# Second block of a two-block transformer: attention, projection and norms woven tile by tile, with inverse roots iterated on VectorE

### Which function is being tuned?

```python
h = rms_norm(x, pre_mix_norm)                      # 512 x 1024
q, k, v_a, u, v_s = split(h @ w_in)                # five parts of width 512
q, k = partial_rotary(q, positions), partial_rotary(k, positions)
# 8 heads of 64; causal keys at distance <= 128, every 4th and every 16th key as further patterns
attn = dilated_mixture_attention(q, k, v_a)
u = gelu(u); v = layer_norm(gelu(v_s), ln_gain, ln_bias)
mixed = tril(w_spatial) @ v + b_spatial            # inside chunks of 128 tokens, 8 groups of 64
sgu = u * mixed
y = concat(rms_norm(attn, g1), rms_norm(sgu, g2)) @ w_out
x = x + rms_norm(y, post_mix_norm)
h = rms_norm(x, pre_ffn_norm)
f = (silu(h @ w_gate) * (h @ w_up)) @ w_down       # inner width 2816
out = x + rms_norm(f, post_ffn_norm)
# rms_norm(x, g) = x * rsqrt(mean(x * x) + 1e-6) * g, row by row
```

### Which lines change?

The order of the five input projections becomes gating values, u, q, k, v, and the weights lie in that order. The layer norm, the spatial mixing and the squares of the gating norm are done between these projections. The turns of q and k come after the last projection, beside those of the gating norm. Attention takes the tiles from the last to the first. In the same loop of now 28 steps each tile, once attended, is normed, turned, projected (the gating half of its features first, the attention half a step later, in two banks of their own), normed again, added to the residual and normed for the feed-forward. All four w_out items are held through the loop. In the norms of gating, attention output, y2 and feed-forward input, and in the layer norm, ScalarE's square root and VectorE's reciprocal give way to an iteration on VectorE: a first guess by a shift and a subtraction on the bits, and three steps. The first block and its norms, and the last norm, keep the root.

```diff
-        units2 = [(tile, c) for tile in range(TILES) for c in range(4)]
+        BACKWARD = list(reversed(range(TILES)))
+        units2 = [(tile, c) for tile in BACKWARD for c in range(4)]
+        NORMED, TURNED, PROJECTED, COPIED, ADDED, SCALED, HALVED = (
+            [4 * r + s for r in range(TILES)] for s in (7, 8, 9, 10, 11, 12, 15))
+        STEPS2 = HALVED[-1] + 1
...
...
-        attn_norm = Norm("attn", lambda n: o2[:, n, :], W2, EPS2, "g_out", 0, lambda n: ("o2", 4 * n + 3),
-                         usual_buffers, after=(("attended2",),), dst_after=(("projected",),))
-        post_norm = Norm("post", lambda n: y2[:, n, :], D, EPS2, None, 0, lambda n: ("y2_made", n, 1), usual_buffers,
-                         on_scalar=True)
-        ff_norm = Norm("ff", lambda n: resid[:, n, :], D, EPS2, "g_pre_ffn", 0, lambda n: ("mixed2", n), usual_buffers)
+                         usual_buffers, dst_after=(("projected",),), order=BACKWARD, stat=16, iterated=True)
+        attn_norm = Norm("attn", lambda n: o2[:, n, :], W2, EPS2, "g_out", 0,
+                         lambda n: ("o2", 4 * BACKWARD.index(n) + 3), attn_buffers, dst_after=(("projected",),),
+                         order=BACKWARD, stat=28, iterated=True)
+        post_norm = Norm("post", lambda n: y2[BACKWARD.index(n) % 2], D, EPS2, None, 0, lambda n: ("y2_made", n, 1),
+                         usual_buffers, on_scalar=True, stat=40, iterated=True)
+        ff_norm = Norm("ff", lambda n: resid[:, n, :], D, EPS2, "g_pre_ffn", 0, lambda n: ("mixed2", n), usual_buffers,
...
+                token_major(job, xt, 2, by_tile_ready(pre_norm), lambda tile: (made, *job[1:], tile))
+            token_major_all(("v_gate",), "v_gate_made")
+            token_major_all(("u_gate",), "u_made")
+            token_major_all(("qk", 0), "qk_made")
+            for g in range(8):
+                bank = claim("all", ("spatial", g), ("gated", g))
+                pe.wait_ge(*at("v_normed", TILES - 1))
+                pe.wait_ge(*at("causal"))
+                T.matmul(bank[:, 0:256], w_sp[:, g, :], v_gate[:, :, g * DH:(g + 1) * DH], start=True,
+                         stop=True).then_inc(*up("banks_filled", "spatial", g))
+            mark("banks_filled", "gates_mixed")
+            token_major_all(("qk", 1), "qk_made")
+            token_major_all(("v2",), "v2_made")
+            mark("banks_filled", "projected")
+            turn_norm(gate_norm, BACKWARD[0])
+            turn_norm(gate_norm, BACKWARD[1])
             for which in range(2):
                 for tile in range(TILES):
                     bank = claim("all", ("qk_t", which, tile), ("qk_turned", which, tile))
                         done = T.transpose(bank[:, c * P:(c + 1) * P], qk[:, which, tile, c * P:(c + 1) * P], ident)
                     done.then_inc(*up("banks_filled", "qk_t", which, tile))
             mark("banks_filled", "qk_all_turned")
-            token_major(("u_gate",), xt, 2, by_tile_ready(pre_norm), lambda tile: ("u_made", tile))
-            token_major(("v_gate",), xt, 2, by_tile_ready(pre_norm), lambda tile: ("v_gate_made", tile))
-            mark("banks_filled", "projected")
+            turn_norm(gate_norm, BACKWARD[2])
+            turn_norm(gate_norm, BACKWARD[3])
...
+            held = [take() for _ in range(4)]
+            y2_banks = [None, None]
+            def project_gating(tile):
+                for half in range(2):
+                    n, w = held[2 * half + 1]
+                    wait_item(n)
+                    y2_banks[half] = claim("fill", ("y2", half, tile), ("y2_made", tile, half))
+                    pe.wait_ge(*at(*gate_norm.done(tile)))
+                    for c in range(4):
+                        done = mm3(y2_banks[half], [of_tile(h, 4 + c, tile) for h in xt],
+                                   [h[:, c * 512:(c + 1) * 512] for h in w], c == 0, False)
+                    if tile == BACKWARD[-1]:
+                        done.then_inc(*up("items_used", "item_used", n))
+            def project_attention(tile):
+                for half in range(2):
+                    n, w = held[2 * half]
+                    wait_item(n)
+                    pe.wait_ge(*at(*attn_norm.done(tile)))
+                    for c in range(4):
+                        done = mm3(y2_banks[half], [of_tile(h, c, tile) for h in xt],
+                                   [h[:, c * 512:(c + 1) * 512] for h in w], False, c == 3)
+                    done.then_inc(*up("banks_filled", "y2", half, tile))
+                    if tile == BACKWARD[-1]:
+                        mark("banks_filled", "item_used", n)
+            for s in range(STEPS2):
                 if s < len(units2):
                     scores2(s)
+                if 0 <= s - 3 < len(units2):
+                    values2(s - 3)
                 if 0 <= s - 2 < len(units2):
                     turn_probabilities2(s - 2)
...
-                if s >= 3:
-                    values2(s - 3)
-                if 9 <= s < 13:
...
-            token_major(("y2", 0), xt, 2, lambda c, tile: attn_norm.done(tile), lambda tile: ("y2_made", tile, 0))
-            def turn_post(step):
-                for k, tile in step:
-                    if k == 4:
-                        turn_norm(ff_norm, tile)
-            token_major_by_tile(("y2", 1), xt, 2, lambda c, tile: attn_norm.done(tile), lambda tile: ("y2_made", tile, 1),
-                                turns(6, TILES, 2), turn_post)
+                for r, tile in enumerate(BACKWARD):
+                    if s == HALVED[r]:
+                        turn_norm(ff_norm, tile, "fill")
+                    if s == PROJECTED[r]:
+                        project_attention(tile)
+                    if s == TURNED[r]:
+                        turn_norm(attn_norm, tile, "fill")
+                        project_gating(tile)
...
             act.wait_ge(*at("cosine_angle"))
             A.activation(cos_a[:, :, :], cos_a[:, :, :], ACT.Sin).then_inc(*up("sines", "cosine"))
+            A.dma_start(ln_rows[:, :], ln_rows_src).then_inc(*up("ln_rows_in", "ln_rows_in", by=16))
+            A.dma_start(w_sp[:, :, :], t["w_spatial"]).then_inc(*up("spatial_in", "spatial_in", by=16))
+            split_next()
+            split_next()
+            for tile in range(TILES):
+                A.activation(v_gate[:, tile, :], filled("v_gate", tile), ACT.Gelu,
+                             accum_out=v_mean[:, tile:tile + 1]).then_inc(*up("v_gate_made", "v_gate_made", tile))
+            split_next()
+            split_next()
+            for tile in range(TILES):
+                A.activation(u_gate[:, tile, :], filled("u_gate", tile), ACT.Gelu).then_inc(
+                    *up("u_made", "u_made", tile))
             for which in range(2):
                 split_next()
                 split_next()
                 for tile in range(TILES):
                     A.activation(qk[:, which, tile, :], filled("qk", which, tile), ACT.Copy).then_inc(
                         *up("qk_made", "qk_made", which, tile))
+            norm_scale(gate_norm, BACKWARD[0])
+            norm_scale(gate_norm, BACKWARD[1])
             split_next()
             split_next()
             for tile in range(TILES):
                 A.activation(v2[:, tile, :], filled("v2", tile), ACT.Copy).then_inc(*up("v2_made", "v2_made", tile))
+            norm_high(gate_norm, BACKWARD[0])
+            norm_scale(gate_norm, BACKWARD[2])
+            norm_high(gate_norm, BACKWARD[1])
+            norm_scale(gate_norm, BACKWARD[3])
             for which, dst in ((0, q2t), (1, k2t)):
                 for tile in range(TILES):
                     A.activation(dst[:, :, tile * P:(tile + 1) * P],
                                  filled("qk_t", which, tile).rearrange("p (c t) -> p c t", c=4), ACT.Copy).then_inc(
                         *up("qk_turned", "qk_turned", which, tile))
-            split_next()
-            split_next()
-            for tile in range(TILES):
-                A.activation(u_gate[:, tile, :], filled("u_gate", tile), ACT.Gelu).then_inc(
...
-            def post_step(step):
-                for k, tile in step:
-                    if k == 0:
+                for r, tile in enumerate(BACKWARD):
+                    if s == HALVED[r]:
+                        norm_high(ff_norm, tile)
+                    if s == SCALED[r]:
+                        norm_scale(ff_norm, tile)
+                    if s == COPIED[r]:
+                        for half in range(2):
+                            bank = filled("y2", half, tile)
+                            if r >= 2:
+                                act.wait_ge(*at("mixed2", BACKWARD[r - 2]))
+                            A.activation(y2[r % 2][:, half * 512:(half + 1) * 512], bank, ACT.Copy).then_inc(
+                                *up("y2_made", "y2_made", tile, half))
...
```

(144 more changed lines are left out.)

189 lines of the change are left out of this document (52 added, 137 removed).

### What did one profiled run look like?

How to read it: one execution, slowest core, us unless ns; L and a number is a source line. 1 busy time by engine, 2 the same in 40 slices (tenths; PEclk the granted TensorE clock), 3 DMA queues, 4 the chain that set the end, 5 groups by cost and what they waited for, 6 DMA issues and landing times.

```text
span 2389.9 us, 27222 instructions
## 1 busy us (share of the span) xinstructions
PE 2238.9 (94%) x11009; PEld 1921.3 (80%) x11009; DVE 1501.9 (63%) x2323; ACT 986.9 (41%) x1434; POOL 606.6 (25%) x337
## 2 busy tenths in 40 slices
PE   6999998999899999989999999999899777999998
PEld 4756887889899988978888988888678556888887
DVE  3574345799998988847767777877841734332233
ACT  3453333333348988833333333323333434222322
POOL 1000002335453444414524434444110012000000
PEclk9999999999999999999999999999999768999999
DMA  4101233226358989987888878999422102222222
GB/s 148 54 18 66 98 123 114 72 89 211 115 177 286 346 338 343 344 298 287 324 292 313 322 290 332 370 357 346 180 80 88 36 14 75 98 96 98 97 96 80
DMA packets 127549, 448.63 MB, mean 188 GB/s; under 512 B 9408, under 2 KB 58688, under 8 KB 98752
## 3 DMA queue, kind: packets, MB, share of 16 engines
q1 hardware_dynamic: 31536, 225.46, 26.5%
q0 software_dynamic: 36864, 134.23, 15.5%
q10 hardware_dynamic: 59024, 87.20, 10.2%
HBM read 403.86 MB, written 42.99 MB: 187 GB/s over the span
## 4 chain that ended last, share of the span: by engine, by line
PE 64%; DVE 21%; ACT 9%; DMA 3%; issue 2%; ACTq 0%; POOL 0%; DVEq 0%
PE bank L432 20%; PE bank L434 20%; PE bank L433 20%; ACT hot_w L1163 3%; ACT staged L1178 2%; DVE low L1437 2%; ACT high L924 2%; DVE hot L1786 1%; DMA row_xt_low<-in_u_experts,row_i 1%; DMA raw<-in_v_experts 1%; PE bank L842 1%; DVE top_i L1649 1%; PE bank L584 1%; DVE key_score L1651 1%; DVE top_i L1655 1%
## 5 line engine op out<-in xcount | busy, mean ns | idle before, releaser
L1437 DVE TENSOR_TENSOR low<-raw,high 128x2048 fp32r<-128x2048 f32 x183 | 419.5, 2297 | 540.0 <-ACT high L924 538.6
L432 PE MATMUL bank<-xt_high,high 128*128 128x384 f32 (+1 forms) x1736 | 639.0, 368 | 28.3 <-ACT hidden L1118 11.7
L433 PE MATMUL bank<-xt_low,high 128*128 128x384 f32 (+1 forms) x1736 | 624.9, 360 | 0.0
L434 PE MATMUL bank<-xt_high,low 128*128 128x384 f32 (+1 forms) x1736 | 624.5, 360 | 0.0
L924 ACT ACTIVATE high<-raw 128x2048 fp32r<-128x2048 f32 x211 | 402.7, 1912 | 271.0 <-DMA raw<-in_weights 142.8
L432 PEld LDWEIGHTS bank<-xt_high,high 128*128 128x128 f32 x1736 | 330.1, 190 | 69.5 <-issue 37.0
L434 PEld LDWEIGHTS bank<-xt_high,low 128*128 128x128 f32 x1736 | 329.4, 190 | 28.7
L433 PEld LDWEIGHTS bank<-xt_low,high 128*128 128x128 f32 x1736 | 330.2, 190 | 27.0 <-issue 0.2
L432 PE MATMUL bank<-high,weight_high 128*128 128x512 f32 x768 | 299.1, 389 | 0.6 <-DVE weight_low L1827 0.5
L434 PE MATMUL bank<-high,weight_low 128*128 128x512 f32 x768 | 299.0, 389 | 0.0
L433 PE MATMUL bank<-low,weight_high 128*128 128x512 f32 x768 | 299.0, 389 | 0.0
(11 more groups left out here) (256 smaller groups left out, 3194.8 us busy)
## 6 DMA issues: line engine op xcount, KB each, us to landing
raw<-in_weights SPq DMA_DIRECT2D x83, 1024.0 KB, 4.8
raw<-in_u_tiles SPq DMA_DIRECT2D x64, 1024.0 KB, 6.7
raw<-in_v_experts SPq DMA_DIRECT2D x64, 1024.0 KB, 6.9
expert_gates<-staged ACTq DMA_DIRECT2D x12, 2048.0 KB, 11.3
gate_in<-expert_gates ACTq DMA_DIRECT2D x32, 768.0 KB, 10.6
spilled_hidden<-hidden ACTq DMA_DIRECT2D x20, 768.0 KB, 8.0
hidden<-spilled_hidden ACTq DMA_DIRECT2D x20, 768.0 KB, 8.5
resid<-in_x SPq DMA_DIRECT2D x4, 512.0 KB, 6.5
```

The lines of the kernel that those rows point to most:

```text
L432: T.matmul(o, l[0], r[0], start=first, stop=False)
L433: T.matmul(o, l[0], r[1], start=False, stop=False)
L434: return T.matmul(o, l[1], r[0], start=False, stop=last)
L1437: V.tensor_tensor(low_items[n % RING][:, :], raw_items[n % RING][:, :], high_items[n % RING][:, :].bitcast(F32), ALU.subtract).then_inc(*u ...
```

### How long did it take before?

| | before |
|---|---|
| median of 3 executions | 2392.71 us |
| profiled execution, its own time | 2391.8 us |
| span of the profile | 2389.9 us |
| TensorE busy | 2238.9 us (94%) |
| VectorE busy | 1501.9 us (63%) |
| ScalarE busy | 986.9 us (41%) |
| GpSimd busy | 606.6 us (25%) |
| mean granted TensorE clock | 0.966 |

### What was expected?

No engine is full; programs wait for each other inside single units and norms, and weaving fills waits with projection. 13 + 87 + 45 - 3 = 142 us against 164, 22 saved: 2369 us, range 2349 to 2387.

### Faster or slower?

The edit cost 0.82% of the run time.

The changed kernel took 2413.66 us (median of 7 executions, 2400.33 to 2415.35) against 2392.79 us before (7 executions, 2390.95 to 2394.95): ratio 1.0082, 95% interval 1.007 to 1.0094. It is slower. In a second measurement, beside the experiments, it took 2406.19 us against 2391.51, ratio 1.0058 (1.0032 to 1.0084). The ratios are those on record; they can differ by up to 0.0007 from the quotients of the medians. Its executions spread more than those of before: 2394 to 2418 us over ten, against 2384 to 2399 over thirty-one. The trace of the first measurement is of its shortest execution, 2400.33 us at a mean granted clock of 0.967; the other six took 2413 to 2415 us at 0.959 to 0.962.

The account below looks back on a forecast made before the run.

Parts of the forecast that it names:

- a stretch of 142 us: From the last input projection to the feed-forward products: 13 + 87 + 45 - 3 = 142 us against 164.
- 22 us more: Saving forecast for the woven stretch, 142 us against 164, with some us more if the clock stays up.
- the tail of 45 us: After the 16 units are issued: last tile's attention, norm, projection, post norm and feed-forward norm one after another, 45 us.
- 100 us of TensorE and 90 us of VectorE: Work forecast in the woven stretch: VectorE carries about 90 us, TensorE about 100 at full clock.
- what comes ahead of attention: Before attention, q and k are turned and the fourth w_out item is loaded and split: about 13 us.
- the steps with attention: Woven loop in fixed order until the 16 attention units are issued: estimated at 87 us.
- The gain of 3 us in the dense projections: Dense stretch ends 2 to 3 us earlier, since the turns leave it and the mixing enters; 3 in the sum.
- About 2 us a norm, 24 us for twelve: Iteration in the loop's norms: ten dependent operations of 0.15 us or more, near 2 us each, 24 us for twelve.
- The strongest way to the other side: VectorE's norm work every fourth step stalls attention, TensorE stays at lower clock: 8 us more per round, 2402 us; slower 0.07.
- a little more if the clock stayed up: In the woven stretch, some us saved beyond the 22 us if the clock stays up.

### Why was the prediction wrong?

The prediction was 2369 us, from a stretch of 142 us in place of 164 between the last input projection and the feed-forward products. The stretch took 174 us in the trace, and the kernel 2413.7 us, 1.0082 times before; in a second measurement it took 2406.2 us, 1.0058 times before.

**The main cause.** The inverse roots iterated on VectorE make the kernel slower. Ten small dependent operations, 1.93 us a norm, take the place of a trip to ScalarE, and most of the difference is on the path. Put alone into the kernel before, the iteration made it 16.3 us slower (1.0061, 1.0047 to 1.0075). In the woven kernel, with the roots of the twelve norms in the loop back on ScalarE, the time was 9.5 us less and could not be told from that of the kernel before (1.0012, 0.999 to 1.0035). The weaving, which was to pay for it and for 22 us more, pays nothing that could be measured, and with the iteration in both the kernel is as slow woven (1.0058 and 1.0082) as not woven (1.0061). The reason is on VectorE: three iterations and the wide passes stand in one block of about 13 us, beside which TensorE has nothing to do.

**The step that failed: the tail of 45 us.** What follows the last attention unit was counted as the chain of the last tile alone. When that unit has its maximum, three of the four tiles have yet to be added and two of them to be normed and projected, and the loop has one place for each in four steps. The tail is two full rounds of 29 us and a last chain of 20, 79.0 us (79.1 in a second trace). In a round VectorE works 13 us (the gain of the feed-forward norm, two wide passes for the residual, a square, the square of the attention norm, three iterations) while TensorE waits 11.7 and 13.7 us, and then TensorE turns and projects 48 matmuls; in the second round VectorE waits 13.0 us for them without a break. The engines alternate. Adding up 100 us of TensorE and 90 us of VectorE in the whole stretch and seeing room for both said nothing about this. The iteration is the smaller part of the error: with the roots on ScalarE the tail still took 69.2 us, 24 over the forecast. The terms for what comes ahead of attention (12.8 us for 13) and for the steps with attention (82.2 us for 87) held. The gain of 3 us in the dense projections was 0.9. Of the 31 us that these terms are over the forecast together, the tail has 34.

**The iteration: right in size, wrong in place.** About 2 us a norm, 24 us for twelve, was near the truth: 1.93 us each, 23 for twelve, and 5.6 us more where GpSimd stretched single operations. But it was booked as filling of an engine with room. With all but the first guess taken out, seven operations a norm fewer, the kernel fell by 17.6 us, and twelve times 1.4 is 17, so close to all of it was on the path. What it replaced was not in the sum at all: 0.63 us a norm in the kernel before. The Trainium skill, "VectorE: DVE Perf Modes", in its section on the TRN2 errata, says that an operation from SBUF pays a fixed extra latency per instruction. The traces fit that: on one element per partition an operation takes 0.14 to 0.22 us, and squaring 512 takes only 0.68.

**The strongest way to the other side had the right block and the wrong place.** The prediction named, at a chance of 0.07, about 12 us of norm work on VectorE at every fourth step, and gave 2402 us. The block is 13 us and TensorE does stand for it. With one square and one iteration (3.2 us) moved out of it to a step in which VectorE would have waited, the tail fell from 79.1 to 72.7 us, twice 3.2, with no operation less; the kernel was then 9.4 us over before. With the gating half of the projection moved to TensorE's wait ahead of the block, the kernel took 2398.1 us, 8.1 less. But that way had the block stall attention and hold the clock down, at 8 us for each of four rounds. The steps with attention took 5 us less than forecast, and all of the excess is behind them, so that its 2402 us lies near the measured time is partly luck. Its chance was still too low: the block and its size were in the rows, and no term of the sum spoke against it.

**The clock.** The prediction hoped for a little more if the clock stayed up. Over the span the mean clock is 0.967 in the changed kernel's trace and 0.966 before. Inside the stretch it rose from 0.70 to 0.83 in the steps with attention, and it was 0.71 in the tail, where the part behind attention had 0.78 before. In TensorE's wait of 13.7 us the granted clock was 0.59 on the mean; behind it twelve matmuls ran at half the rate, which cost 2.5 us of that round. So the clock is a small part of a round and follows from the wait. It goes with the spread between executions: in four traces of woven kernels, the changed one twice, the gating half ahead and the split block, the steps with attention took 79.5 us at a granted clock of 0.85, 82.2 at 0.83, 88.1 at 0.73 and 92.5 at 0.69. In the last of these TensorE was busy all of 40 us at 0.50, the lower level of 1.2 GHz. The last two have edits of their own, so how much of this is the execution and how much the edit stays open.

**What stays open.** The two traces compared above are 8.7 us apart and the medians 20.9. The traced execution of the changed kernel is 13 us under its median; that goes with the mean clock (0.967 in the traced execution, 0.961 in the median one), and no trace shows where these 13 us are lost. The size of the weaving alone is open too: the interval allows from 0.1% faster to 0.35% slower, and the gating norms and the layer norm kept their iteration in that kernel.

**A small one.** The four output-projection items are held to the end of the loop. The first feed-forward item can be loaded only at 2005.6 us and is split behind everything else, and TensorE waits for its low part until 2028.67, 2.5 us after the last norm is ready. Before the change, TensorE began its feed-forward work 0.1 us after the last norm was ready.

### What carries over to other kernels?

When a pipeline is woven over few items, write out the last rounds by name: with four tiles and a latency of three rounds, nearly half of the stretch (79 of 174 us) is drain, and the free time of the engines there can't be filled by work that waits for the same tile. Before a round trip between engines is replaced by small operations on one engine, take both from the trace, with the table changes: here the trip held VectorE for 0.63 us a norm before, 1.3 us in the woven loop with four table changes, and the operations for 1.93. And if a block of work on one engine is already in the rows, ask of each round what the other engine has to do beside it, and put that into the sum.

### What did the runs show of the hardware?

Small VectorE operations are stretched when they fall beside GpSimd. An operation on one element with two inputs in SBUF, 0.16 to 0.22 us otherwise, took 1.00 to 1.21 us when it fell beside GpSimd's subtraction on 128x512 (1.28 us alone; two take 2.49). This is the timeline of the changed kernel in its second block:

```profile
1952.19 0.16 DVE L1503 SCALAR_TENSOR_TENSOR newton<-newton 128x1 f32<-128x1 f32 x1
1952.31 2.49 POOL L2180 TENSOR_TENSOR xt_low<-xt_gained,xt_high 128x512 fp32r<-128x512 f32 x2 [17.05 <-ACT xt_high L1003]
1952.38 1.21 DVE L1495 SCALAR_TENSOR_TENSOR newton<-newton 128x1 f32<-128x1 f32 x1
1953.62 1.19 DVE L1503 SCALAR_TENSOR_TENSOR newton<-newton 128x1 f32<-128x1 f32 x1
1954.85 0.22 DVE L1495 SCALAR_TENSOR_TENSOR newton<-newton 128x1 f32<-128x1 f32 x1
```

The two long operations are about as long as one GpSimd operation each, and the third, which starts when GpSimd is done, is short again. The Trainium skill, "SBUF — State Buffer", section "SBUF: two separate sides", says that VectorE and GpSimd share a pair of ports that one instruction holds alone for its whole length. The trace agrees. In the whole stretch the 72 small operations with two inputs took 19.3 us where 0.22 and 0.16 us each would be 13.7, 5.6 us more, about 2 in each of the three blocks of the tail. With the small two-input operations taken out, the wide ones beside GpSimd took 2.12 and 2.17 us instead of 1.28 and 1.23, so the cost stays as long as the two engines work at the same time.
